# Delta rule stage: norms of q and k rooted in four rows and spread by TensorE, GpSimd arithmetic moved, decays taken in later items, inverse begun by quarters

**Profiler page.** One profiled execution on the slowest core, in us unless ns is written; L12 is line 12 of the kernel. 1 busy time (PEld: TensorE's weight loads), 2 busy tenths in 40 slices (PEclk: granted clock), 3 DMA queues, 4 the chain that ended last, 5 costly groups with the idle time before them and its releaser, 6 DMA issues.

```text
span 2857.2 us, 47483 instructions
## 1 busy us (share of the span) xinstructions
PE 2455.6 (86%) x18966; PEld 2203.0 (77%) x18966; DVE 1932.1 (68%) x3450; ACT 1292.7 (45%) x2183; POOL 522.2 (18%) x315
## 2 busy tenths in 40 slices
PE   0997878689999999987687799999999869767786
PEld 0994478689999999766587699999999659656685
DVE  7857388966666666554698866666666564566975
ACT  1234243855454545434436754554544344345313
POOL 1440035012112111000062011111111000012310
PEclk9997989989999999998899899999999989778898
DMA  7551234256666666542343366666666535132200
GB/s 277 197 195 78 88 119 133 90 177 213 216 221 218 212 216 212 198 165 101 133 148 103 114 215 215 211 211 218 219 212 223 173 119 191 47 106 96 89 1 15
DMA packets 64490, 456.03 MB, mean 160 GB/s; under 512 B 7152, under 2 KB 7280, under 8 KB 10768
## 3 DMA queue, kind: packets, MB, share of 16 engines
q1 hardware_dynamic: 60480, 438.40, 43.6%
q0 software_dynamic: 3792, 14.61, 1.5%
HBM read 451.93 MB, written 1.05 MB: 159 GB/s over the span
## 4 chain that ended last, share of the span: by engine, by line
PE 64%; DVE 19%; ACT 9%; issue 5%; POOL 1%; DMA 1%; PEldq 0%; POOLq 0%; DVEq 0%; PEld 0%; ACTq 0%
PE PS L290 64%; ACT HI L1406 2%; ACT rows L1336 2%; DVE route L1233 1%; DVE route L1230 1%; DVE route L1240 1%; DVE route L1226 1%; DVE Y L2135 1%; DVE Cl L1433 1%; DVE LO L529 1%; POOL LO L535 1%; DVE TMP L328 1%; DVE route L1236 1%; DVE Y L2137 1%; ACT HI L1090 1%
## 5 line engine op out<-in xcount | busy, mean ns | idle before, releaser
L290 PE MATMUL PS<-h_part,HI 128*128 128x256 f32 x4800 | 900.0, 288 | 56.1 <-DVE LO L529 33.4
L290 PEld LDWEIGHTS PS<-h_part,HI 128*128 128x128 f32 x4800 | 779.1, 196 | 77.5 <-issue 36.6
L290 PE MATMUL PS<-h_part,LO 128*128 128x256 f32 x2400 | 687.4, 286 | 0.0
L290 PEld LDWEIGHTS PS<-h_part,LO 128*128 128x128 f32 x2400 | 469.9, 196 | 0.0
L1362 POOL TENSOR_TENSOR TMP<-TMP,gT 128x512 f16<-128x512 f16 x192 | 228.2, 1189 | 1091.3 <-DVE TMP L1354 1091.3
L290 PE MATMUL PS<-HI,Ch 128*128 128x512 f32 x1024 | 340.6, 414 | 23.9 <-DVE Cl L1433 23.9
L1406 ACT CAST HI<-ring 128x1024 fp32r<-128x1024 f32 x256 | 267.9, 1047 | 196.3 <-PE PS L290 196.3
L1542 DVE TENSOR_TENSOR LO<-ring,HI 128x1024 fp32r<-128x1024 f32 x200 | 244.8, 1224 | 111.3 <-ACT HI L1406 106.7
L1530 DVE TENSOR_TENSOR LO<-ring,HI 128x1024 fp32r<-128x1024 f32 x200 | 244.9, 1225 | 108.8 <-ACT HI L1090 108.8
L290 PE MATMUL PS<-LO,Ch 128*128 128x512 f32 x1024 | 317.2, 391 | 0.0
L290 PE MATMUL PS<-HI,Cl 128*128 128x512 f32 x1024 | 316.7, 391 | 0.0
(11 more groups left out here) (362 smaller groups left out, 3884.8 us busy)
## 6 DMA issues: line engine op xcount, KB each, us to landing
ring<-w_uv SPq DMA_DIRECT2D x200, 1024.0 KB, 4.9
ring<-w_ada SPq DMA_DIRECT2D x48, 1024.0 KB, 6.2
ring<-w_up SPq DMA_DIRECT2D x28, 1024.0 KB, 4.8
ring<-w_down SPq DMA_DIRECT2D x28, 1024.0 KB, 4.9
ring<-w_ad SPq DMA_DIRECT2D x24, 1024.0 KB, 5.0
ring<-w_abin SPq DMA_DIRECT2D x16, 1024.0 KB, 4.8
ring<-w_wq SPq DMA_DIRECT2D x16, 1024.0 KB, 4.9
ring<-w_min SPq DMA_DIRECT2D x16, 1024.0 KB, 4.9
```

The lines of the kernel that those rows point to most:

```text
L290: return pe.matmul(out, lhsT, rhs, start=start, stop=stop)
```

**Old kernel.**

| | before |
|---|---|
| median of 3 runs | 2858.19 us (2853.77 to 2860.67) |
| profiled execution, its own time | 2858.51 us |
| span of the profile | 2857.2 us |
| TensorE busy | 2455.6 us (86%) |
| VectorE busy | 1932.1 us (68%) |
| ScalarE busy | 1292.7 us (45%) |
| GpSimd busy | 522.2 us (18%) |
| mean granted TensorE clock | 0.938 |

**Reference program.**

```python
def gdn_branch(h, w_in, conv_w, a_log, dt_bias, norm_w, w_out):
    proj = h @ w_in                                   # 256 x 1024 @ 1024 x (4*1024 + 16)
    qkv = jax.nn.silu(causal_depthwise_conv(proj[..., :3 * W], conv_w))
    z = proj[..., 3 * W:4 * W]
    q = l2_normalize(qkv[..., :W].reshape(shp))       # x * rsqrt(sum(x * x) + 1e-6), by head
    k = l2_normalize(qkv[..., W:2 * W].reshape(shp))
    v = qkv[..., 2 * W:].reshape(shp)
    g = -jnp.exp(a_log) * jax.nn.softplus(a + dt_bias)
    beta = jax.nn.sigmoid(bt)
    o = chunk_gated_delta_rule(q, k, v, g, beta)
    o = o * lax.rsqrt(jnp.mean(jnp.square(o), axis=-1, keepdims=True) + RMS_EPS)
    o = o * norm_w * jax.nn.silu(z.reshape(shp))
    return o.reshape(B, S, W) @ w_out
...
# in chunk_gated_delta_rule, for each chunk and head
    g_cum = jnp.cumsum(g, axis=-1)
    decay_incl = jnp.exp(jnp.where(incl, g_cum[..., :, None] - g_cum[..., None, :], NEG))
    lmat = jnp.einsum('bhncd,bhnjd->bhncj', k_beta, k) * decay_strict
    rhs = jnp.concatenate([v * beta[..., None], k_beta * jnp.exp(g_cum)[..., None]], axis=-1)
    sol = lax.linalg.triangular_solve(lmat + jnp.eye(C), rhs, lower=True, unit_diagonal=True)
```

**Patch.**

- The squares of four heads' tiles are summed into four rows of one bank (a matmul for each piece of 512 columns, with a column of ones in place r), rooted and inverted there as 4 x 512, and a matmul with four rows of weights spreads each row to 128 partitions; VectorE multiplies q or k by that bank.
- VectorE makes all the low parts of this stage's weights; GpSimd makes none. The scalings that GpSimd did in the second part go to ScalarE (by columns, in levels 1 and 2), the norm's weight goes into the turning of the output.
- ScalarE writes the first product of the convolution from the bank; VectorE adds the other three.
- The decays are taken in items 11 to 14 in place of 2 to 5, their exponentials in item 15 in place of 6.
- In the second part, lower triangles, first X and first NT are made by quarters; the first Y is X turned by TensorE and copied by ScalarE.

```diff
+        else:
+            put(f"mt{b}", m.T * 1.0)
+    put("pick", np.broadcast_to(np.eye(4).reshape(1, 16), (128, 16)))
+    put("spread", np.kron(np.eye(4), np.ones(128))[np.minimum(p, 4) % 4] * (p < 4)[:, None])
     put("gdn_end", np.zeros((128, 0)))
     return np.ascontiguousarray(np.concatenate(cols, 1))
...
     eps = EG[:, 16:17]
     cw = prm("conv").rearrange("p (n j) -> p n j", j=4)
     q16 = Y[:, 0:16, :].rearrange("p n t -> p (n t)")
-    sums = lambda n: (TMP, LN)[n // 4][:, n % 4 * 512:n % 4 * 512 + 512]
-    NORM_AT = {7: 0, 8: 1, 10: 2, 11: 3, 12: 4, 13: 5, 14: 6, 15: 7}
+    squares_at = lambda n: (TMP, LN)[n // 4][:, n % 4 * 512:n % 4 * 512 + 512]
+    rnorm = lambda k: HT[0:4, 512 * k:512 * k + 512]
+
+
+    NORM_AT = {7: 0, 8: 1, 9: 2, 10: 3, 11: 4, 12: 5, 13: 6, 14: 7}
+    DECAY_AT = {11: 0, 12: 1, 13: 2, 14: 3}
...
     GDN_BANKS = []
     for n in range(16):
-        GDN_BANKS.append(("group", 2 * n))
-        if n >= 12:
-            GDN_BANKS.append(("group", 2 * n + 1))
-            continue
-        GDN_BANKS.append(("group", 2 * n + 1))
-        if 1 <= n < 9:
-            GDN_BANKS.append(("sum", n - 1))
+        GDN_BANKS += [("group", 2 * n), ("group", 2 * n + 1)]
+        if n in NORM_AT:
+            GDN_BANKS.append(("norm", NORM_AT[n]))
     GDN_AT = {x: i for i, x in enumerate(GDN_BANKS)}
...
                 pe.wait_ge(*g_in.at(1))
                 mm(PS[:, 7, 0:16], gc("utri"), ga, True, True).then_inc(cum.up(), 1)
-            if 2 <= n < 6:
-                k = n - 2
+            if 1 <= n < 9:
+                k, r = (n - 1) // 4, (n - 1) % 4
+                pe.wait_ge(*sq.at(n))
+                if n == 5:
+                    pe.wait_ge(*root.at(1))
+                t = mm(PS[0:4, 6, :], gc("pick")[:, 4 * r:4 * r + 4], squares_at(n - 1), r == 0, r == 3)
+                if r == 3:
+                    t.then_inc(ssum.up(), 1)
+            if n in NORM_AT:
+                k, r = NORM_AT[n] // 4, NORM_AT[n] % 4
+                i = GDN_AT["norm", NORM_AT[n]]
+                bank_free(i)
+                pe.wait_ge(*recip.at(k + 1))
+                mm(PS[:, i % 6, :], gc("spread")[0:4, 128 * r:128 * r + 128], rnorm(k), True, True).then_inc(
+                    sg.here("spread")[0].up(), 1)
+            if n in DECAY_AT:
+                k = DECAY_AT[n]
                 hh = k % 2
                 pe.wait_ge(*gcol.at(k + 1))
                 if k >= 2:
                     pe.wait_ge(*dread.at(k - 1))
+                elif k == 0:
+                    pe.wait_ge(*root.at(2))
                 for h4 in range(4):
                     t = mm(PS[:, 6 + k % 2, h4 * 128:(h4 + 1) * 128], gr[:, hh * 4 + h4, :], gc("utri"), True, True)
                 t.then_inc(dbank.up(), 1)
...
-                act.activation(sums(n - 1), q16[:, (n - 1) * 512:n * 512], ACT.Square).then_inc(sq.up(), 1)
+                act.activation(squares_at(n - 1), q16[:, (n - 1) * 512:n * 512], ACT.Square).then_inc(sq.up(), 1)
+            if n == 15:
+                act.wait_ge(*d_diff.at(1))
+                act.activation(D, D, ACT.Exp, scale=-1.0)
+                act.activation(DT, DT, ACT.Exp)
+                act.activation(GE, GE, ACT.Exp)
+                act.activation(EG[:, 0:8], EG[:, 0:8], ACT.Exp)
+                act.activation(EG[:, 8:16], gcm[:, 8:16], ACT.Exp).then_inc(d_exp.up(), 1)
             for b in range(2):
                 i = 2 * n + b
...
-                act.copy(cvs[i % 4][:, 3:259], src).then_inc(evac.up(), 1)
-            if 1 <= n < 9:
-                act.wait_ge(*ssum.at(n))
-                act.copy(sums(n - 1), PS[:, GDN_AT["sum", n - 1] % 6, :]).then_inc(sum_in.up(), 1)
-            if n == 6:
-                act.wait_ge(*d_diff.at(1))
-                act.activation(D, D, ACT.Exp, scale=-1.0)
-                act.activation(DT, DT, ACT.Exp)
-                act.activation(GE, GE, ACT.Exp)
-                act.activation(EG[:, 0:8], EG[:, 0:8], ACT.Exp)
-                act.activation(EG[:, 8:16], gcm[:, 8:16], ACT.Exp).then_inc(d_exp.up(), 1)
-            if n in (6, 9):
-                act.wait_ge(*sum_in.at(4 if n == 6 else 8))
+                act.copy(cvs[i % 4][:, 3:259], src)
+                act.activation(Y[:, i, :], src, ACT.Copy, scale=cw[:, i, 3:4]).then_inc(evac.up(), 1)
+            if n in (5, 9):
+                act.wait_ge(*ssum.at(1 if n == 5 else 2))
                 act.wait_ge(*eps_in.at(1))
-                z_ = TMP if n == 6 else LN
-                act.activation(z_[:, :], z_[:, :], ACT.Sqrt, bias=eps).then_inc(root.up(), 1)
+                act.wait_ge(*read_done("gab", 0))
+                act.activation(rnorm(n // 9), PS[0:4, 6, :], ACT.Sqrt, bias=eps[0:4, :]).then_inc(root.up(), 1)
...
-            if n + 2 < 16 and n in (0, 3, 6, 9, 12):
+            if n + 2 < 16:
                 dve_lo(gd, "gin", n + 2, n + 2)
             for b in range(2):
                 i = 2 * n + b
@@ -2129,9 +2141,9 @@
                     break
                 y, cv = Y[:, i, :], cvs[i % 4]
                 dve.wait_ge(*evac.at(i + 1))
-                dve.tensor_scalar(y, cv[:, 3:259], cw[:, i, 3:4], None, ALU.mult).then_inc(d.up(), 1)
                 for j in (2, 1):
-                    dve.wait_ge(*d.now())
+                    if j == 1:
+                        dve.wait_ge(*d.now())
                     dve.scalar_tensor_tensor(y, cv[:, j:j + 256], cw[:, i, j:j + 1], y, ALU.mult, ALU.add).then_inc(d.up(), 1)
                 dve.wait_ge(*d.now())
...
                 dve.wait_ge(fetched["gdn"], 16)
-            if 2 <= n < 6:
-                k = n - 2
+            if n in (6, 10):
+                k = n // 10
+                dve.wait_ge(*root.at(k + 1))
+                dve.reciprocal(rnorm(k), rnorm(k)).then_inc(recip.up(), 1)
+            if n in NORM_AT:
+                k = NORM_AT[n]
+                y = q16[:, k * 512:k * 512 + 512]
+                dve.wait_ge(*spread.at(k + 1))
+                dve.scalar_tensor_tensor(y, y, 128.0 ** -0.5 if k < 4 else 1.0, PS[:, GDN_AT["norm", k] % 6, :],
+                                         ALU.mult, ALU.mult).then_inc(normed.up(), 1)
+            if n in DECAY_AT:
+                k = DECAY_AT[n]
                 c, hh = k // 2, k % 2
                 n0 = c * 8 + hh * 4
                 if k >= 2:
@@ -2159,26 +2181,16 @@
...
-            if n == 6:
+            if n == 14:
                 dve.wait_ge(*dread.at(4))
                 dve.tensor_tensor(EG[:, 0:8], glast, gcm[:, 0:8], ALU.subtract).then_inc(d_diff.up(), 1)
-                dve.wait_ge(*d_exp.at(1))
-                dve.tensor_tensor(EG[:, 8:16], be[:, 8:16], EG[:, 8:16], ALU.mult).then_inc(d.up(), 1)
-                dve.wait_ge(*d.now())
-                dve.tensor_scalar(EG[:, 8:16], EG[:, 8:16], -1.0, None, ALU.mult).then_inc(d.up(), 1)
-            if n in NORM_AT:
-                k = NORM_AT[n]
-                z_, y = sums(k), q16[:, k * 512:k * 512 + 512]
-                dve.wait_ge(*root.at(k // 4 + 1))
-                dve.reciprocal(z_, z_).then_inc(d.up(), 1)
-                dve.wait_ge(*d.now())
-                dve.scalar_tensor_tensor(y, y, 128.0 ** -0.5 if k < 4 else 1.0, z_, ALU.mult, ALU.mult).then_inc(d.up(), 1)
+        dve.wait_ge(*d_exp.at(1))
+        dve.tensor_tensor(EG[:, 8:16], be[:, 8:16], EG[:, 8:16], ALU.mult).then_inc(d.up(), 1)
+        dve.wait_ge(*d.now())
+        dve.tensor_scalar(EG[:, 8:16], EG[:, 8:16], -1.0, None, ALU.mult).then_inc(d.up(), 1)
...
         pool.dma_start(GC, cst_d[:, gc0:CONST_AT["gdn_end"][0]]).then_inc(fetched["gdn"], 16)
-        for n in range(16):
-            if n + 2 < 16 and n not in (0, 3, 6, 9, 12):
-                pool_lo(gd, "gin", n + 2, n + 2)
...
-        for u, (c, hh) in enumerate(CHUNKS):
             pe.wait_ge(*v_in.at(u + 1))
             transpose4(u, lambda j: Y[:, 8 + hh * 4 + j, c * 128:(c + 1) * 128]).then_inc(k_t.up(), 1)
-
-        pe.wait_ge(*x0.at(1))
-        pe.wait_ge(*k_in.at(4))
+        for u in range(4):
+            pe.wait_ge(*x0.at(u + 1))
+            pe.wait_ge(*lt_in.at(u + 1))
+            transpose4(4 + u, lambda j: Xm[:, 4 * u + j, :]).then_inc(x0_t.up(), 1)
+
         for li, b in enumerate(LEVELS):
             NT = NTs[li % 2]
-            pe.wait_ge(*nt.at(li + 1))
             for q in range(4):
                 if li:
+                    pe.wait_ge(*nt.at(li + 4))
                     pe.wait_ge(*up_y.at(4 * (li - 1) + q + 1))
+                else:
+                    pe.wait_ge(*nt.at(q + 1))
+                    pe.wait_ge(*k_in.at(q + 1))
...
                 for r in range(4):
                     n = 4 * q + r
                     t = mm(PS[:, q, r * 128:(r + 1) * 128], NT[:, n, :], Xm[:, n, :], True, True)
                 t.then_inc(xt.up(), 1)
             if li == 0:
-                pe.wait_ge(*y0v.at(1))
-                pe.wait_ge(*y0p.at(1))
-                pe.wait_ge(*lt_in.at(4))
```

(173 more changed lines are left out.)

14 lines of the change are left out of this document (7 added, 7 removed).

**Estimate beforehand.** VectorE's work falls to about 95 of 128 us, so TensorE bounds the first part: 111 us of work plus waits make 138, a gain of 22; the first update comes about 7 us earlier: 2829 us, 2812 to 2848.

**After the run.** The edit saved 0.95% of the run time.

The changed kernel takes 2830.87 us (median of four runs, 2828.14 to 2832.79) against 2858.61 us for four runs of the kernel before, a ratio of 0.9905 with a 95% interval of 0.9887 to 0.9922: 27.7 us less, where 2829 had been forecast. The profiled executions stand at 2826.8 and 2857.2 us of span, 30.4 us apart.

The account below looks back on a forecast made before the run.

Parts of the forecast that it names:

- The mechanism of the splits: First part: VectorE's own work, stretched beside GpSimd's splits, sheds some 26 us; nine splits at 2.28 us add 20.5 us.
- the reciprocals: First part: VectorE loses six of eight reciprocals, 20 us, helping leave about 95 of 128 us, so TensorE becomes the limit.
- The sum of the first part: First part: TensorE's 111 us of work plus start, waits, decay round trips and closing exponentials make 138 us, a gain of 22.
- TensorE's work: First part: sixteen items 92 us at full clock, the norms' sums and spreads 14, the decays 5; 111 us.
- The waits: First part, added to TensorE's 111 us: 7 us start, 6 for root and reciprocal, 8 decay round trips, 6 closing exponentials.
- decay round trips: First part, items 11 to 14: the decays' round trips add 8 us to TensorE's work.
- the wait on a reciprocal in item 10: First part, item 10: TensorE waits on a reciprocal; 6 us together with the wait on a root in item 5.
- the root in item 5: First part, item 5: TensorE waits on a root; 6 us together with the wait on a reciprocal in item 10.
- the start: First part: 7 us of start, added to TensorE's 111 us of work.
- the closing exponentials: End of the first part: exponentials and a table load outlast the last item by 6 us.
- The second part: Head of the second part: by quarters, with four more transposes and copies, the first update comes about 7 us earlier.
- The other side: First part: roots, spreads and decays stop TensorE each item, clock near 0.66, 10 us an item: 2870 us; slower 0.03.

**Why the prediction came true, and where its reasons did not.**

**The main cause.** Two thirds or more of the 20 us gained in the first part come from taking nine weight splits off GpSimd: that alone, in the kernel before, takes 2858.8 to 2843.5 us (ratio 0.9946, 0.9932 to 0.9960) and the first part from 162.2 to 144.8 us, while the whole change takes that part to 142.2. Giving only the splits back to GpSimd in the changed kernel loses 13.8 us of that part. The second cause is the new head of the inverse, by quarters and without GpSimd's arithmetic: with the second part put back alone the kernel loses 9.1 us (the intervals allow some 2 to 16), and the first update comes 30.0 us after the part's start in place of 19.9. Which of the two, the quarters or the quiet GpSimd, brings it was not separated. The new norms and the new place of the decays give nothing that can be measured: with both put back the kernel took 2825.4 us, ratio 0.9888 (0.9873 to 0.9904), against 0.9905 (0.9887 to 0.9922) for the whole change.

**The mechanism of the splits was foreseen, its weight was not.** The prediction said that VectorE's convolution steps are stretched while GpSimd splits a weight, by 26 us in all, and set 20.5 us of splits against it, a net of 6 us of work. The work did fall by 6 us with the splits moved alone (128.7 to 122.7). But the part fell by 18. A step of 0.48 us that begins together with a split lasts 4.89 us, to the end of the split; silu, the square and TensorE's next sum wait for it, and so does the next weight that VectorE has to split. With the splits moved alone TensorE waits 33.6 us in place of 48.1, of it 5.1 in place of 16.1 for low parts of weights and 14.9 in place of 21.4 for squares. A split on VectorE takes 2.28 us, and stands in the program ahead of the wait for the next group; VectorE's waits for groups fall from 16.9 to 1.4 us. Summing busy time missed where in the chain it stood. That GpSimd's own splits, 4.64 us each, came too late for TensorE is no rival of weight: it waited 2.6 us for one of them before, and for none where the changed kernel had them back.

While a split ran from 2584.34 to 2588.98 us in the kernel before, the steps for the decays went at their usual pace. Timeline of GpSimd, then of VectorE:

```profile
2584.34 4.64 POOL L535 TENSOR_TENSOR LO<-ring,HI 128x2048 fp32r<-128x2048 f32 x1 [15.74 <-ACT HI L523]
```

```profile
2585.19 0.34 DVE L2157 SCALAR_TENSOR_TENSOR DT<-PS,SM,GC 128x128 f32<-128x128 f32 x1
```

They read one operand in PSUM and one tensor in SBUF; the convolution steps that were held read two in SBUF. The Trainium skill has this on its page "SBUF — State Buffer", section "SBUF: two separate sides": the port pair that VectorE and GpSimd share is locked for a whole instruction by whichever begins first, a VectorE operation needs it in a 2-port performance mode, or with two SBUF inputs against a GpSimd operation that reads SBUF, and "the other fully blocks". The trace agrees: 4.89 us against 0.48 for two inputs in SBUF, 0.34 us unchanged for one in PSUM and one in SBUF. A single input in SBUF does not free a step in every case: the convolution's first product reads one tensor there, and beside a split that ran from 2624.30 to 2628.80 us in the kernel before it took 1.74 us in place of 0.35 (which mode it ran in, no run shows):

```profile
2627.21 1.74 DVE L2132 TENSOR_SCALAR Y<-cv,PR 128x256 f32<-128x256 f32 x1 [7.69 <-ACT cv L2076]
```

**The step that failed: the reciprocals.** The prediction counted six reciprocals of 3.34 us, 20 us of VectorE, as what makes TensorE the limit. The count is right (two of 3.33 us are left), and so is VectorE's total, put at 95 us and measured at 95.5. But it buys no time: with the norms alone as before VectorE has 115.3 us to do in the part in place of 95.5, TensorE 108.1 in place of 120.7, and the part lasts 141.0 us in place of 142.2. What the norms take off VectorE they in part put on TensorE, where the eight spreads cost 9.0 us, and either limit ends at the same point. With reciprocals in the chain to the last microsecond (decays early as well) it is 140.0.

**The sum of the first part, 138 us, was close, since it was taken on the engine that does limit the changed kernel.** TensorE's work was put at 111 us and is 120.7, at a mean granted clock of 0.91 and with sums and spreads at 18.6 in place of 14. The waits were put at 27 us and are 19.5: decay round trips, with the wait on a reciprocal in item 10 that the longest of them holds, 8.4 in place of 8 + 3; the root in item 5, 2.9 in place of 3; the start 4.8 in place of 7; the closing exponentials 3.4 in place of 6. The errors of 10 and 8 us cancel to 2 by luck. It is a right length for the changed kernel with a wrong account of why the old one was longer.

**The decays.** Their round trips between TensorE and VectorE were said to cost 8 us in their new place; that they cost about as much in the old one (TensorE waited 7.9 us for the decays' columns there, 8.4 in the changed kernel) was not said, and the run with them early again, at 2826.6 us, shows that moving them neither gains nor loses.

**The second part** was sized at 7 us by making the first steps in quarters, and gives 9.1. The mask of the next level takes 2.28 us in place of 5.70 with GpSimd quiet, and it is done 3 us before it is needed, so that it leaves the chain as a whole. That mask and three steps ahead of it were stretched by 11 us in all beside GpSimd's arithmetic, of which the prediction named the mask's share alone. The first part's forecast gain of 22 us was 2 too large and this one 2 too small, so that the total fits better than its parts.

**The other side**, a TensorE stopped in each item at a clock of 0.66 and 2870 us, did not come: its mean granted clock in the first part rose from 0.85 to 0.91, and to 0.90 with the splits moved alone.

**What stays open.** The first product of the convolution on ScalarE was not isolated. The kernel with norms and decays as before differs from the one with the splits alone by this product and by the second part: 2825.4 against 2843.5 us, 18 us, of which the second part explains 9; the first part is 140.0 against 144.8 us. That leaves some 5 to 9 us for the product with those norms, argued by difference, with intervals about as wide.

**What to carry to other kernels.**

Before moving work between engines to balance their busy times, look for instructions of one that last much longer than their median and lie beside an instruction of the other: there the helping engine costs more than it saves, and what it costs stands where others wait. Work put ahead of a wait that an engine has anyway costs less than its length: 20.5 us of splits went onto the busiest engine, and the part became 17.4 us shorter. Where two engines share a limit closely, relieving one of 20 us at the price of 10 on the other may change nothing; undoing one part at a time told that, and the total that agreed with the forecast did not.

**What the runs showed of the hardware.**

A reciprocal of 4 x 512 takes VectorE 3333 ns, one of 128 x 512 takes 3344: with 512 columns it costs the same on 4 partitions and on 128, so packing four norms into four rows does the work of four in the time of one. The prediction had counted on this.

In these meetings VectorE pays nearly all. The split that held up a step for 4.89 us took 4.60 us itself, one that met steps going at their usual pace 4.64. The longest splits, 4.96 us before and 5.01 with the splits given back, began while VectorE was within a step of 1.23 us: GpSimd, coming second, lost about 0.4 us.
